# Expert layer of a hybrid diffusion block: half the tokens by dense products over all expert rows, half by row gathers

## The diff under test

Tokens 256 to 511 (tiles 2 and 3, `AT` to `LT`) keep the row gathers. Tokens 0 to 255 (`TA` = 256) go another way: every one of the 16,384 rows is multiplied, in `NE` = 128 table tiles of 128 rows.

First half, step e over `peer_u`: SP loads table tile e (1 MB) into `table_rows`; TensorE transposes it in four chunks into PSUM; ScalarE copies each chunk to its float32r high part, VectorE subtracts for the low part (`u_lower`); TensorE multiplies by the 256 tokens' `h2T_dense`, 16 × 3 matmuls of 256 columns; ScalarE takes the Gelu and SP stores the result (`dense_hidden`, 128 experts by 256 tokens, 128 KB). Within the same step VectorE uses two gathered rows and merges two weights (`merge_weight`: for one choice of each token the sum of all its gates for that expert), and GpSimd gathers two rows and scatters two columns of merged weights, each 128 values of 4 bytes, to their places in `dense_weights` in memory.

Second half, step e over `peer_v`: SP loads the table tile and, for its 128 experts, the hidden values and the weights; VectorE multiplies them (`weigh`); ScalarE makes the high parts; the low part of the table tile is made half by VectorE (`v_lower`) and half by GpSimd; TensorE adds activation by table tile to all eight PSUM banks, 2 × 4 × 3 matmuls of 512 columns (`sums`). VectorE uses two more gathered rows in each step. `final` of a tile does what lines 2020 to 2026 did; tile 2's comes in step 8 of the second half and the others at the end.

`dense_weights` is set to zero by 16 stores of 1 MB at the end of SP's program in `routes`. `h2T` is split in two parts of 256 tokens, so the query products become twice as many of half the width. Expert numbers are kept as float32 and turned to integers once. The loops of the layer are written out, apart from TensorE's, and the expert layer's buffers lie where `h2T` and the routing tiles were.

The diff, cut; the removed body of `expert_layer` is the one printed above, and names of semaphores, buffers, `gather_gelu`, `final_root` and `final` are left out.

```diff
-                    nc.scalar.activation(h2T[0][:, kk, :], ps[:, kk % 8, :], ACT.Copy).then_inc(high_done, 1)
+                    nc.scalar.activation(h2T[0][0][:, kk, :], ps[:, kk % 8, 0:TA], ACT.Copy)
+                    nc.scalar.activation(h2T[1][0][:, kk, :], ps[:, kk % 8, TA:LAT], ACT.Copy).then_inc(high_done, 1)
...
-                    nc.vector.tensor_tensor(h2T[1][:, kk, :], ps[:, kk % 8, :], exact(h2T[0][:, kk, :]), ALU.subtract).then_inc(low_done, 1)
+                    nc.vector.tensor_tensor(h2T[0][1][:, kk, :], ps[:, kk % 8, 0:TA], exact(h2T[0][0][:, kk, :]), ALU.subtract)
+                    nc.vector.tensor_tensor(h2T[1][1][:, kk, :], ps[:, kk % 8, TA:LAT], exact(h2T[1][0][:, kk, :]), ALU.subtract).then_inc(low_done, 1)
...
+                sp.wait_ge(zeroed, 1)
+                for n in range(NE * TA // D):
+                    sp.dma_start(flat_gates[n], zeros[:, :]).then_inc(zero_out, 16)
+                sp.wait_ge(zero_out, 16 * (NE * TA // D))
...
-                    for kk in range(KD):
-                        mm = split_products(nc, ps[:, b, :], (wh[:, b, kk, :], wl[:, b, kk, :]), [x[:, kk, :] for x in h2T], kk == 0, kk == KD - 1)
+                    for part, tokens in enumerate(h2T):
+                        for kk in range(KD):
+                            mm = split_products(nc, ps[:, b, part * TA:(part + 1) * TA], (wh[:, b, kk, :], wl[:, b, kk, :]), [x[:, kk, :] for x in tokens], kk == 0, kk == KD - 1)
...
+def expert_layer(k, x1, experts, weights, h2A, dense):
+
+    nc, ps = k.nc, k.psum
+    RING = 8
     PER = PH * TOPK
...
+            def load_table(n):
+                sp.dma_start(raw[:, n % 2, :], tables[n // NE][(n % NE) * P:(n % NE + 1) * P, :]).then_inc(raw_in[n % 2], 16)
...
+            def store_hidden(e):
+                sp.wait_ge(gelu_done, e + 1)
+                sp.dma_start(k.hid_d[e], held[:, e % 2, :]).then_inc(hid_out[e % 2], 16)
+
+            def load_hidden(e):
+                sp.dma_start(hg[:, e % 2, 0, :], k.hid_d[e]).then_inc(hg_in[e % 2], 16)
+                sp.dma_start(hg[:, e % 2, 1, :], k.gate_d[e]).then_inc(hg_in[e % 2], 16)
...
+            load_table(0)
+            load_h2(AT)
+            load_table(1)
+            for e in range(NE):
+                sp.wait_ge(turned, 4 * e + 4)
+                load_table(e + 2)
+                if e >= 1:
+                    store_hidden(e - 1)
+                if e == NE // 2 + 8:
+                    sp.wait_ge(used, PER)
+                    load_h2(AT + 1)
+            store_hidden(NE - 1)
+
+            sp.wait_ge(hid_done, NE)
+            sp.dma_start(rows[:, 0, :], k.mod_d[0:1, 5 * D:6 * D].to_broadcast([P, D])).then_inc(rows_in, 16)
+            sp.dma_start(rows[:, 1, :], k.inp["final_norm_w"][None, :].to_broadcast([P, D])).then_inc(rows_in, 16)
+            for b in range(2):
+                sp.wait_ge(hid_out[b], 16 * NE // 2)
+            sp.wait_ge(weight_out, 16 * AT * PER)
+            load_hidden(0)
+            load_hidden(1)
+            for e in range(NE):
+                sp.wait_ge(act_done, e + 1)
+                if e + 2 < NE:
+                    load_hidden(e + 2)
+                sp.wait_ge(v_low_dve, e + 1)
+                sp.wait_ge(v_low_pool, e + 1)
+                if e + 2 < NE:
+                    load_table(NE + e + 2)
+                if e == 24:
+                    store_final(0)
+            for n in range(1, LT):
+                store_final(n)
+            sp.wait_ge(stored, 16 * LT)
...
+            def turn_chunk(e, b, c):
+                if c == 0:
+                    pe.wait_ge(raw_in[b], 8 * (e - b) + 16)
+                if not (isinstance(e, int) and e == 0):
+                    pe.wait_ge(u_low, 4 * e + c - 3)
+                for j in range(CH):
+                    kk = CH * c + j
+                    tr = nc.tensor.transpose(ps[:, c, j * P:(j + 1) * P], raw[:, b, kk * P:(kk + 1) * P], ident)
+                tr.then_inc(turned, 1)
+
+            def products(e, b, c):
+                pe.wait_ge(u_low, 4 * e + c + 1)
+                if c == 0 and not (isinstance(e, int) and e < 2):
+                    pe.wait_ge(gelu_done, e - 1)
+                for kk in range(CH * c, CH * c + CH):
+                    cols = slice(kk * P, (kk + 1) * P)
+                    mm = split_products(nc, ps[:, 4 + b, 0:TA], (high[:, b, cols], low[:, b, cols]), [x[:, kk, :] for x in h2A], kk == 0, kk == KD - 1)
+                if c == 3:
+                    mm.then_inc(hid_done, 1)
+
+            def pair_of_tiles(i):
+                for b in (1, 0):
+                    e = 2 * i + 2 - b
+                    for c in range(4):
+                        turn_chunk(e, b, c)
+                        products(e - 1, 1 - b, c)
...
+            def sums(i, b, start, stop):
+                e = 2 * i + b
+                pe.wait_ge(v_high, e + 1)
+                pe.wait_ge(v_low_dve, e + 1)
+                pe.wait_ge(v_low_pool, e + 1)
+                pe.wait_ge(act_low, e + 1)
+                for t in range(AT):
+                    tokens = slice(t * P, (t + 1) * P)
+                    chunk = [slice(j * CW, (j + 1) * CW) for j in range(D // CW)]
+                    mm = split_products(nc, [ps[:, 4 * t + j, :] for j in range(D // CW)], (ah[:, b, tokens], al[:, b, tokens]),
+                                        [(high[:, b, c], low[:, b, c]) for c in chunk], start, stop)
+                mm.then_inc(v_used, 1)
...
+            def u_split(e):
+                b = e % 2
+                for c in range(4):
+                    if c == 0 and e >= 2:
+                        a.wait_ge(hid_done, e - 1)
+                    a.wait_ge(turned, 4 * e + c + 1)
+                    nc.scalar.activation(high[:, b, c * CW:(c + 1) * CW], ps[:, c, :], ACT.Copy).then_inc(u_high, 1)
+
+            def take_hidden(e):
+                a.wait_ge(hid_done, e + 1)
+                if e >= 2:
+                    a.wait_ge(hid_out[e % 2], 16 * (e // 2))
+                nc.scalar.activation(held[:, e % 2, :], ps[:, 4 + e % 2, 0:TA], ACT.Gelu).then_inc(gelu_done, 1)
...
+            for e in range(NE):
+                u_split(e)
+                if e >= 1:
+                    take_hidden(e - 1)
+                if e == NE // 2:
+                    gather_gelu(0)
+            take_hidden(NE - 1)
+            for e in range(NE):
+                b = e % 2
+                a.wait_ge(raw_in[b], 16 * (NE // 2 + e // 2 + 1))
+                if e < 2:
+                    a.wait_ge(hid_done, NE - 1 + e)
+                else:
+                    a.wait_ge(v_used, e - 1)
+                nc.scalar.activation(high[:, b, :], raw[:, b, :], ACT.Copy).then_inc(v_high, 1)
+                a.wait_ge(act_done, e + 1)
+                nc.scalar.activation(ah[:, b, :], act[:, b, :], ACT.Copy).then_inc(act_high, 1)
...
+            def use_row(n):
+                t, phase, j = n // (2 * PER), n // PER % 2, n % PER
+                slot = n % RING
+                row = ring[:, slot, :]
+                if phase == 0 and j == 0:
+                    dve.wait_ge(h2_in, 16 * t + 16)
+                if phase == 1 and j == 0:
+                    dve.wait_ge(row_gelu, t + 1)
+                    v.tensor_tensor(acts[:, :], acts[:, :], weights[:, AT + t, :], ALU.mult).then_inc(row_acts, 1)
+                    dve.wait_ge(row_acts, t + 1)
+                    if t:
+                        dve.wait_ge(stored, 16)
+                dve.wait_ge(row_in[slot], 16 * (n // RING + 1))
+                if phase == 0:
+                    v.tensor_tensor_reduce(row, row, h2s[:, :], 1.0, 0.0, ALU.mult, ALU.add, hid[:, j:j + 1]).then_inc(used, 1)
+                elif j == 0:
+                    v.tensor_scalar(y[:, :], row, acts[:, 0:1], None, ALU.mult).then_inc(used, 1)
+                else:
+                    dve.wait_ge(used, n)
+                    v.scalar_tensor_tensor(out=y[:, :], in0=row, scalar=acts[:, j:j + 1], in1=y[:, :], op0=ALU.mult, op1=ALU.add).then_inc(used, 1)
+
+            def merge_weight(t, j):
+                if PER * t + j >= 2:
+                    dve.wait_ge(merged_done, PER * t + j - 1)
+                v.scalar_tensor_tensor(out=same[:, j % 2, :], in0=experts[:, t, :], scalar=experts[:, t, j:j + 1], in1=weights[:, t, :], op0=ALU.is_equal, op1=ALU.mult,
+                                       accum_out=merged[:, t, j:j + 1]).then_inc(merged_done, 1)
+
+            def u_lower(e, c):
+                cols = slice(c * CW, (c + 1) * CW)
+                dve.wait_ge(u_high, 4 * e + c + 1)
+                v.tensor_tensor(low[:, e % 2, cols], ps[:, c, :], exact(high[:, e % 2, cols]), ALU.subtract).then_inc(u_low, 1)
+
+            def weigh(e):
+                b = e % 2
+                dve.wait_ge(hg_in[b], 16 * e - 16 * b + 32)
+                v.tensor_tensor(act[:, b, :], hg[:, b, 0, :], hg[:, b, 1, :], ALU.mult).then_inc(act_done, 1)
+
+            def v_lower(e):
```

(59 more changed lines are left out.)

218 lines of the change are left out of this document (114 added, 104 removed).

## The computation

```python
experts = jnp.take_along_axis(cand_i, pos, axis=-1).reshape(nt, PEER_HEADS * PEER_TOPK)
gates = jax.nn.softmax(best_s, axis=-1).reshape(nt, PEER_HEADS * PEER_TOPK)
hid = jnp.einsum('ted,td->te', u[experts], xb, preferred_element_type=jnp.float32)
act = (jax.nn.gelu(hid, approximate=False) * gates).astype(xb.dtype)
return jnp.einsum('te,ted->td', act, v[experts])
```

## The kernel as it stood

| | |
|---|---|
| median of 3 runs | 6135.12 us (6133.2 to 6140.82) |
| span of the profiled execution | 6134.8 us |
| busy: TensorE, VectorE, ScalarE, GpSimd | 2702.1, 3964.2, 604.5, 3200.9 us |
| moved by DMA | 1384.38 MB, of it 1073.84 MB on GpSimd's queue |
| `expert_layer`: first transfer issued to end | 3290.5 to 6134.8 us |

### One profiled run, no edit

One profiled execution on the slowest core, in us unless ns is written; L12 is line 12 of the kernel. 1 busy time (PEld: TensorE's weight loads), 2 busy tenths in 40 slices (PEclk: granted clock), 3 DMA queues, 4 the chain that ended last, 5 costly groups with the idle time before them and its releaser, 6 DMA issues. The chain is left out here.

```text
span 6134.8 us, 45197 instructions
## 1 busy us (share of the span) xinstructions
PE 2702.1 (44%) x14507; PEld 2157.5 (35%) x14507; DVE 3964.2 (65%) x4739; ACT 604.5 (10%) x670; POOL 3200.9 (52%) x1475
## 2 busy tenths in 40 slices
PE   6799998978688888789670000000000000000000
PEld 2678886754577676569560000000000000000000
DVE  0234464234465665343588888888888888888888
ACT  0122121213211111111210000000000000000000
POOL 0243223323211211220224888888888888888887
PEclk9699998988899898799885555555555555555555
DMA  6254336440000000242315999999999999999998
GB/s 234 89 199 137 101 130 211 160 152 0 23 9 9 17 9 3 79 166 63 117 48 227 380 384 379 373 398 373 383 379 387 389 392 383 378 383 384 389 376 335
DMA packets 374740, 1384.38 MB, mean 226 GB/s; under 512 B 26927, under 2 KB 203367, under 8 KB 239735
## 3 DMA queue, kind: packets, MB, share of 16 engines
q0 software_dynamic: 147968, 1073.84, 44.3%
q1 hardware_dynamic: 214775, 280.33, 13.7%
q10 hardware_dynamic: 11904, 29.01, 1.2%
HBM read 1352.10 MB, written 31.00 MB: 225 GB/s over the span
## 5 line engine op out<-in xcount | busy, mean ns | idle before, releaser
L2018 DVE SCALAR_TENSOR_TENSOR expert_sum<-expert_rows,expert_acts,expert_sum 128x2048 f32<-128x2048 f32 x512 | 1206.2, 2356 | 211.5 <-DMA expert_rows<-in_peer_v,gather_index 154.2
L2000 DVE CUSTOM_DVE_ANT_0 expert_rows<-expert_rows,h_tile 128x2048 f32<-128x2048 f32 x512 | 1169.0, 2295 | 184.3 <-DMA expert_rows<-in_peer_u,gather_index 160.1
L1973 POOL DMA_INDIRECT expert_rows<-in_peer_v,gather_index x512 | 1124.9, 2197 | 188.6 <-issue 136.8
L1973 POOL DMA_INDIRECT expert_rows<-in_peer_u,gather_index x512 | 1078.5, 2106 | 189.7 <-issue 137.6
L671 POOL TENSOR_TENSOR w_low<-w_raw,w_high 128x2048 fp32r<-128x2048 f32 x76 | 360.4, 4746 | 724.9 <-ACT w_high L552 724.9
L235 PE MATMUL psum<-hT_high,w_high 128*128 128x512 f32 (+1 forms) x1536 | 573.8, 374 | 60.7 <-POOL w_low L671 60.7
L236 PE MATMUL psum<-hT_low,w_high 128*128 128x512 f32 (+1 forms) x1536 | 555.9, 371 | 0.0
L238 PE MATMUL psum<-hT_high,w_low 128*128 128x512 f32 (+1 forms) x1536 | 518.0, 371 | 0.0
L235 PEld LDWEIGHTS psum<-hT_high,w_high 128*128 128x128 f32 x1536 | 292.5, 190 | 135.0 <-POOL w_low L671 52.5
L628 DVE SCALAR_TENSOR_TENSOR mod_sums<-ada_rows,cond_silu,mod_sums 128x1024 f32<-128x1024 f32 x128 | 243.6, 1903 | 108.6 <-DMA ada_rows<-in_ada_w 103.9
L236 PEld LDWEIGHTS psum<-hT_low,w_high 128*128 128x128 f32 x1536 | 292.3, 190 | 49.7
(11 more groups left out here) (311 smaller groups left out, 5614.4 us busy)
## 6 DMA issues: line engine op xcount, KB each, us to landing
w_raw<-in_w_in SPq DMA_DIRECT2D x38, 2048.0 KB, 10.5
ada_rows<-in_ada_w SPq DMA_DIRECT2D x128, 512.0 KB, 5.4
ada_chunk<-in_ada_w SPq DMA_DIRECT2D x16, 2048.0 KB
w_out_chunk<-in_w_out SPq DMA_DIRECT2D x8, 2048.0 KB, 8.9
w_q_raw<-in_peer_w_q SPq DMA_DIRECT2D x16, 1024.0 KB, 5.7
features<-stage ACTq DMA_DIRECT2D x56, 256.0 KB, 2.5
x<-in_w_branch_attn SPq DMA_DIRECT2D x8, 1024.0 KB
x<-in_w_branch_dn SPq DMA_DIRECT2D x8, 1024.0 KB
```

The costliest lines, as they stand in the source:

```text
L1973: nc.gpsimd.indirect_dma_start(out=ring[:, slot, :], out_offset=None, in_=tables[phase], in_offset=bass.IndirectOffsetOnAxis(ap=idx[:, ban ...
L2000: v.tensor_tensor_reduce(ring[:, b % RING, :], ring[:, b % RING, :], h2s[:, :], 1.0, 0.0, ALU.mult, ALU.add, hid16[:, b:b + 1]).then_inc(u ...
L2018: v.scalar_tensor_tensor(out=y[:, :], in0=ring[:, b % RING, :], scalar=acts[:, ds(i * TURN + b, 1)], in1=y[:, :], op0=ALU.mult, op1=ALU.ad ...
```

## On the chip

Faster: a run takes 8.0% less time than it did.

| | median | runs | ratio to before, 95% interval |
|---|---|---|---|
| before | 6137.97 us | 4 (6133.2 to 6142.99) | |
| after | 5649.68 us | 4 (5647.4 to 5650.83) | 0.9203 (0.919 to 0.9216) |

The account below looks back on a forecast made before the run. Two close limits were taken to bound the kernel: transfers (2.48 us per MB or less) and turns between VectorE and GpSimd (2.75 us a row). Terms: 3307 + 1139 + 12 + 1216 + 12 + 8 + 39 = 5733 us; range 5580 to 6080.

Parts of the forecast that it names:

- The forecast: Whole kernel: 5733 us, with steps of 8.9 us in the first half and 9.5 in the second; chance 0.62.
- the tail: End of the kernel: three `final`s in a row, 3 × 11.6 us, and a store of 4.2: 39 us.
- the border: Between the halves: VectorE waits at `weigh(0)` for last products, Gelu and store, rows loads and hidden load: 12 us.
- rival E: Without index copies transfers go at 423 GB/s: first half 8.2 us by VectorE, second 9.3, total 5617; chance 0.12.
- the term for transfers: First half, each step: 3.277 MB at 381 GB/s, 8.6 us; with 0.3 for scatters it sets the 8.9.
- the ring of eight rows: First half: worth 35 us against 9 of landing, so every sixteenth scatter's wait costs nothing; if empty, up to 10 each.
- Small writes: First half: two scatters a step add 256 writes of 4 bytes, 16 for each engine, taken as 0.3 us.
- Rival C: First half: 4-byte scatters are dear; at 0.3 us each the step is 13.4 and the kernel 6309; chance 0.08.
- the shared turn: Second half: GpSimd's subtraction and VectorE's instructions exclude each other; 9.0 us and handovers, 9.3 a step.
- the loop through two steps: Second half: GpSimd's subtraction, sums, high and low parts, row, gather, next subtraction: 16.7 us, 8.4 a step, not the bound.
- Rival B: Second half: TensorE's clock falls to 1.2 GHz, sums take 10.9 us, 11.1 a step, total 5938; chance 0.14.
- D: Both halves: TensorE stays at 1.2 GHz throughout, 14.8 then 11.1 us a step, total 6693; chance 0.04.

## Review

### Why the prediction was right, and where its steps were not

**Direction and size.** The forecast stood: half of the gathers and of their VectorE work go, and dense work for TensorE fits beside what is left. Against the span the sum is 87 us too high: 84 in the first half, 17 in the second and 3 at the tail, while 16 at the border and 1 at the start went the other way. The range's lower end of 5580 was rival E's, and the time lies between E and the forecast.

**First half: the term for transfers was mis-sized.** I priced 3.277 MB at before's 381 GB/s, though I had read 423 between two index copies and called the rest of each eight rows a turn lost. A rate measured while something else sets the pace is no rate of the transfers. They carry 422, so 7.8 us and not 8.6; 7.90 was measured with the scatters' waits gone, at a share of 1.02, and TensorE, busy for 780.64 of 800 us there, is close behind. Rival E, with 8.2 here, 9.3 in the second half and 5617 in all, was nearer than the forecast, but its bound was not the right one either: it took VectorE, which needs 7.5.

**The step costed at nothing was the one that counted.** I let the ring of eight rows hide the scatters' waits. It hides a wait only if GpSimd can run ahead afterwards. I had put GpSimd at 8.0 to 8.6 a step beside transfers of 8.9, which left it some slack; with the transfers at 7.9 it had none, and 15 waits of 7.4 us (111.4 / 15) took the kernel from 7.90 to 8.28. Two errors, 0.8 too many and 0.38 not counted, stood against each other, and that the sum came this near is in part luck.

**Small writes.** 0.3 us was too much: with and without them the step is 7.9. Rival C is out. The Trainium skill, page "DMA: Bandwidth & Descriptors", section "Specifications", has transfers under 512 B done as read-modify-write; 16 of them for each engine and step can't be seen here beside 422 GB/s. The limit to HBM of about 358 GB/s in the same section of the Trainium skill was passed in the first half of every kernel here with gathers: 397 GB/s in after, 422 in the one with the scatters in turn.

**The border** took 27.9 us, not 12. GpSimd was behind and issued its last scatter at 4377.3, 14 us after VectorE's last row; SP waits for its landing before it loads the weights:

```profile
4377.26 0.99 POOL L2223 DMA_INDIRECT dense_weights<-merged_weights,scatter_index  x1 [0.30 <-issue]
4388.27 0.33 SPq L1962 DMA_DIRECT2D hidden_and_weight<-dense_hidden  x1
...
4391.23 0.42 DVE L2156 TENSOR_TENSOR dense_acts<-hidden_and_weight 128x256 f32<-128x256 f32 x1 [27.94 <-DMA hidden_and_weight<-dense_weights]
```

I had followed the hidden values over the border and not the weights. With the scatters in turn VectorE still waited 22.5 us there, since the loads went out only at 4328.1, 17 us after the last scatter was issued. Without scatters it waited 18.2, so 6 of the 16 us that I had too few aren't the scatters'. With scatters but without the first half's gathers it waited 9.0, less than my 12, which points to landings that are late behind the gathers' transfers.

**Second half: the number was near for the wrong reason.** 9.5 was 9.3 for the shared turn and 0.2 for the transfers. The bare turn is 8.46: my 9.0 had 2.37 for a row where the next instruction starts after 2.21 (4907.40 to 4909.61 below, for one), and the handovers of 0.3 aren't there. What made 9.46 was the loop through two steps that I had cleared at 16.7. Here it is in the kernel without table loads, where it stands alone:

```profile
4895.44 0.77 PE L217 MATMUL psum<-table_high,dense_acts_high 128*128 128x512 f32 x1 [3.96 <-POOL table_low L2236]
...
4903.97 1.92 ACT L2104 ACTIVATE table_high<-table_rows 128x2048 fp32r<-128x2048 f32 x1 [10.18 <-PE psum L220]
...
4905.92 1.23 DVE L2159 TENSOR_TENSOR table_low<-table_rows,table_high 128x1024 fp32r<-128x1024 f32 x1 [4.50 <-ACT table_high L2104]
...
4907.40 2.28 DVE L2133 CUSTOM_DVE_ANT_0 expert_rows<-expert_rows,h_tile 128x2048 f32<-128x2048 f32 x1
...
4909.96 0.94 POOL L2214 DMA_INDIRECT expert_rows<-in_peer_u,gather_index  x1 [5.19 <-DVE hidden L2133]
4910.93 3.55 POOL L2236 TENSOR_TENSOR table_low<-table_rows,table_high 128x1024 fp32r<-128x1024 f32 x1
...
4914.73 0.67 PE L217 MATMUL psum<-table_high,dense_acts_high 128*128 128x512 f32 x1 [4.99 <-POOL table_low L2236]
```

From one start of the sums to the next but one are 19.3 us: sums 8.5 (I had 5.45), high part to `v_lower` 2.0, `v_lower`, `act_lower` and the row 4.0, gather and GpSimd's subtraction 4.8, of which some 1.3 the subtraction stands behind VectorE's second row. The path is the one I had written down, and all its terms but the first were right within a few tenths. The next pair of steps takes 18.3, its sums 7.4 (4914.73 to 4922.12). The sums between them, which follow after 1.1 us at most, take 5.8.

**Rival B, the clock,** explains that first term. Windows of 2 us in the same kernel: the start of the sums at 4895.44, a later part of the run, the gap of 5.0 us, the next start.

```profile
4896.00:4898.00 2.00, 2.00 (x6) 1.61 (x5) 2.00 (x3) 0.00 (x0) 1.10 (x1) 0.50 0.73 176
4904.00:4906.00 2.00, 2.00 (x9) 1.64 (x10) 0.08 (x1) 2.00 (x2) 0.77 (x1) 1.00 0.74 180
4911.00:4913.00 2.00, 0.00 (x0) 0.00 (x0) 2.00 (x3) 1.06 (x2) 2.00 (x1) 1.00 0.72 156
4916.00:4918.00 2.00, 2.00 (x6) 1.56 (x5) 2.00 (x1) 0.00 (x0) 0.40 (x1) 0.50 0.74 172
```

In this stretch every other run of sums begins after TensorE has stood for 4 to 5 us and has a granted clock of 0.50 in its first part. That is the mixture I had named under B and cleared: I gave it sums of 7.3 and got 9.3 a step, under 9.5. With the measured 8.5 and 7.4 the same formula, (16.7 - 5.45 + sums) / 2, gives 9.9 and 9.3, 9.6 in the mean, against 9.36 here and 9.46 in after. B as I priced it, 11.1 a step with the clock at 0.50 throughout, didn't happen: 0.85 over the window in after. As I read it, it and the loop feed each other, which no run shows by itself: the loop makes the gap, the gap the cold start, and the cold start lengthens the loop. With GpSimd's low part first the clock rises to 0.90, with it on VectorE to 0.91. The second loop, by the next load, was nearly as long. Two lines of after, a load and its high part:

```profile
4903.38 0.33 SPq L1952 DMA_DIRECT2D table_rows<-in_peer_v  x1
...
4910.24 1.91 ACT L2106 ACTIVATE table_high<-table_rows 128x2048 fp32r<-128x2048 f32 x1 [5.46 <-DMA table_rows<-in_peer_v]
```

That is 6.9 us, where I had taken 6; in the formula it gives 9.1 a step, and 9.18 was measured with half of the sums gone. D is out: 0.98 in the first half.

**What stays open:** the share of the cold starts in the 9.46 by itself, since no kernel here holds the clock up and leaves the loop as it is; 3.0 and 2.0 us in every second run of sums, so some 1.2 us a step at most, is what the rows allow. The wait of every sixteenth scatter wasn't taken away alone, since different heads can write to one place.

### What to carry to other kernels

A transfer rate read in a stretch is a floor of what the queues can do; if something else beats the rhythm there, price the new stretch by the rate between its beats. A ring hides a producer's wait only where the producer has slack to refill it, so compare its own time per step with the bound before costing a wait at nothing. In a loop that leaves TensorE gaps of 4 to 5 us, price the first part of its work at a clock of 0.50, and put the instruction that others wait for ahead of those that only fill a buffer: here one instruction's place was worth 128 us.

### What the runs showed of the hardware that I had not expected

VectorE is stretched by GpSimd just as GpSimd is by VectorE: a row of 2.28 us that began 0.13 after GpSimd's subtraction took 4.47. Scatters of 4-byte pieces, 32,768 of them in some 1010 us, leave the transfers at 422 GB/s; what is dear is the wait for one to land, 7.4 us in the mean and 21.2 once. A gather, 0.97 us alone, ends 0.8 us after VectorE's row, while a scatter issued in the short merge between two rows gets through in 0.99. And TensorE's clock, after standing for 4 to 5 us, was 0.50 at each of the starts shown.
